# The mixers' output products: plain fp32 weights become split fp32r units

**Profiler page.** How to read it: one execution, slowest core, us unless ns; L and a number is a source line. 1 busy time by engine, 2 the same in 40 slices (tenths; PEclk the granted TensorE clock), 3 DMA queues, 4 the chain that set the end, 5 groups by cost and what they waited for, 6 DMA issues and landing times.

```text
span 1748.7 us, 24006 instructions
## 1 busy us (share of the span) xinstructions
PE 1659.9 (95%) x9104; PEld 1448.4 (83%) x9104; DVE 1353.8 (77%) x1142; ACT 1059.3 (61%) x960; POOL 259.0 (15%) x315
## 2 busy tenths in 40 slices
PE   6979998999899989699999999999999999999996
PEld 6979887999799988588888888888888888888885
DVE  6997456454479766488898998987988988988986
ACT  6545425344446443376776776776777777767774
POOL 2977500000164850000000000000000000000000
PEclk9999998999899999799999999999999999999998
DMA  7433353565444235689999999999999999999992
GB/s 202 153 97 97 110 168 123 191 192 178 136 146 136 87 103 169 216 323 346 359 363 339 356 360 348 359 364 346 351 360 346 352 369 343 355 355 356 352 373 98
DMA packets 236514, 453.78 MB, mean 259 GB/s; under 512 B 12842, under 2 KB 86858, under 8 KB 236442
## 3 DMA queue, kind: packets, MB, share of 16 engines
q1 hardware_dynamic: 235557, 451.51, 73.5%
q0 software_dynamic: 608, 1.21, 0.3%
q10 hardware_dynamic: 277, 0.08, 0.0%
HBM read 451.72 MB, written 1.05 MB: 259 GB/s over the span
## 4 chain that ended last, share of the span: by engine, by line
PE 72%; DVE 14%; POOL 6%; issue 4%; ACT 3%; DMA 1%; SPq 0%; DVEq 0%; ACTq 0%; POOLq 0%
PE bank L1314 21%; PE bank L1316 21%; PE bank L1315 21%; PE bank L1310 6%; DVE conv_acc L1010 3%; DVE raw_lo L867 2%; PE bank L1589 1%; DVE arena L975 1%; DVE unit_lo L1148 1%; POOL arena L509 1%; POOL arena L510 1%; ACT unit_hi L781 1%; ACT raw_hi L577 1%; DMA arena<-in_w_in 1%; DVE arena L964 1%
## 5 line engine op out<-in xcount | busy, mean ns | idle before, releaser
L1148 DVE TENSOR_TENSOR unit_lo<-arena,unit_hi 128x2048 fp32r<-128x2048 f32 x336 | 764.3, 2289 | 126.7 <-ACT unit_hi L781 126.0
L781 ACT ACTIVATE unit_hi<-arena 128x2048 fp32r<-128x2048 f32 x336 | 643.9, 1919 | 214.0 <-PE bank L1316 214.0
L1314 PE MATMUL bank<-unit_hi,picked_hi 128*128 128x512 f32 x896 | 354.5, 396 | 1.7 <-DVE unit_lo L1148 1.6
L1316 PE MATMUL bank<-unit_hi,picked_lo 128*128 128x512 f32 x896 | 349.6, 390 | 0.0
L1315 PE MATMUL bank<-unit_lo,picked_hi 128*128 128x512 f32 x896 | 348.9, 389 | 0.0
L1314 PE MATMUL bank<-hT_hi,raw_hi 128*128 128x256 f32 x960 | 279.8, 291 | 19.3 <-DVE raw_lo L867 12.2
L1315 PE MATMUL bank<-hT_lo,raw_hi 128*128 128x256 f32 x960 | 276.3, 288 | 0.0
L1316 PE MATMUL bank<-hT_hi,raw_lo 128*128 128x256 f32 x960 | 276.2, 288 | 0.0
L867 DVE TENSOR_TENSOR raw_lo<-arena,raw_hi 128x2048 fp32r<-128x2048 f32 x83 | 198.1, 2391 | 100.2 <-ACT raw_hi L577 99.4
L1314 PEld LDWEIGHTS bank<-hT_hi,raw_hi 128*128 128x128 f32 x960 | 189.3, 197 | 22.6 <-issue 13.6
L1314 PEld LDWEIGHTS bank<-unit_hi,picked_hi 128*128 128x128 f32 x896 | 168.2, 188 | 38.2 <-DVE unit_lo L1148 4.6
(11 more groups left out here) (317 smaller groups left out, 1897.5 us busy)
## 6 DMA issues: line engine op xcount, KB each, us to landing
arena<-in_moe_w_gate SPq DMA_DIRECT2D x112, 1024.0 KB, 6.8
arena<-in_moe_w_up SPq DMA_DIRECT2D x112, 1024.0 KB, 7.2
arena<-in_moe_w_down SPq DMA_DIRECT2D x112, 1024.0 KB, 6.7
arena<-in_w_in SPq DMA_DIRECT2D x42, 1024.0 KB, 5.2
arena<-in_ffn_w_gate SPq DMA_DIRECT2D x11, 1024.0 KB, 5.3
arena<-in_ffn_w_up SPq DMA_DIRECT2D x11, 1024.0 KB, 5.3
arena<-in_ffn_w_down SPq DMA_DIRECT2D x11, 1024.0 KB, 5.0
arena<-in_w_o SPq DMA_DIRECT2D x8, 1024.0 KB, 5.0
```

The lines of the kernel that those rows point to most:

```text
L781: act.activation(unit_hi[:, q], unit_raw[:, r], ACT.Copy).then_inc(g["split_hi"], 1)
L1148: dve.tensor_tensor(unit_lo[:, q], unit_raw[:, r], unit_hi[:, q].bitcast(F32), ALU.subtract).then_inc(g["split_lo"], 1)
L1314: pe.matmul(o, lhs_hi, rhs_hi, start=first, stop=False)
L1316: return pe.matmul(o, lhs_lo, rhs_hi, start=False, stop=last)
```

**Old kernel.**

- time before, median of 3 (lowest to highest): 1750.74 us (1749.82 to 1750.83)
- profiled execution, its own time: 1750.76 us
- its span: 1748.7 us
- granted TensorE clock, mean: 0.975
- TensorE matmul busy: 1659.9 us, 95%
- VectorE busy: 1353.8 us, 77%
- ScalarE busy: 1059.3 us, 61%
- chain that ended last: PE 72%, DVE 14%, POOL 6%, issue 4%, ACT 3%
- a block's high part (L577), its low part (L867), mean: 1910 ns, 2391 ns

**Task.**

```python
for l in range(DEPTH):
    h = rmsnorm(x, g_mix[l])
    proj = h @ w_in[l] + b_in[l]
    q, k, v, fz, u, cz, gz = jnp.split(proj, SPLITS, axis=-1)
    att = fox_attention(...)                    # (1, 256, 512)
    ssm = s5_ssm(...)                           # (1, 256, 256), ends in val * sigmoid(gate)
    conv = conformer_conv(...)                  # (1, 256, 256), ends in silu(...)
    gates = jax.nn.sigmoid(gz).reshape(B, L, N_BRANCH, D)
    merged = (gates[:, :, 0] * (att @ w_att_out[l])
              + gates[:, :, 1] * (ssm @ w_ssm_out[l])
              + gates[:, :, 2] * (conv @ w_conv_out[l]))
    x = x + merged @ w_o[l]
    h = rmsnorm(x, g_ffn[l])
    x = x + (swiglu(...) if l % 2 == 0 else moe_swiglu(...))
```

**Modification.** The four output blocks become split blocks U_W to U_W+3. The attention, state and conv results get high and low parts (`att_hi` and so on, laid over other tiles), and TensorE runs `split_product` on them in the order attention, conv, state. The conversions of the blocks are placed in ScalarE's and VectorE's programs. The diff without the declarations of the tiles:

```diff
@@ load order @@
-                load((S_["pe_out"], l * PER["pe_out"] + 3 * i + 3), k_tiles(t["w_att_out"][l][:, c]),
-                     k_tiles(t["w_ssm_out"][l][:, c]), k_tiles(t["w_conv_out"][l][:, c]))
+                load(None, k_tiles(t["w_att_out"][l][:, c]), k_tiles(t["w_ssm_out"][l][:, c]),
+                     k_tiles(t["w_conv_out"][l][:, c]))
@@ ScalarE @@
-                        act.activation(attT[r, j], halves(q)[r, o], ACT.Identity,
+                        act.activation(att_hi[r, j], halves(q)[r, o], ACT.Identity,
...
                 attention_out(l, 1)
+                high_until(m0 + U_W)
                 gate_sigmoids(l, 10, 11)
+                high_until(m0 + U_W + 1)
 
                 act.wait_ge(S_["dve_z"], l * PER["dve_z"] + 2)
                 act.activation(ssm_g[:], ssm_z[:], ACT.Gelu_apprx_tanh).then_inc(S_["act_gelu"], 1)
                 act.wait_ge(S_["dve_ln"], l * PER["dve_ln"] + 3)
                 act.activation(ln_r[:], ln_r[:], ACT.Sqrt).then_inc(S_["act_ln"], 1)
                 gate_sigmoids(l, 11, 12)
+                high_until(m0 + U_W + 2)
                 act.wait_ge(S_["dve_ln"], l * PER["dve_ln"] + 4)
...
                 act.activation(ssm_sig[:], halves(5)[:, :], ACT.Sigmoid).then_inc(S_["act_glu"], 1)
+                act.wait_ge(S_["act_conv"], l * PER["act_conv"] + 2)
+                act.activation(c_hi[:], conv_sig[:], ACT.Copy).then_inc(S_["act_chi"], 1)
+                act.wait_ge(S_["dve_glu"], l + 1)
+                act.activation(z_hi[:], ssm_z[:], ACT.Copy).then_inc(S_["act_zhi"], 1)
 
                 for i in range(4):
+                    high_until(m0 + U_W + 3 + i)
                     act.wait_ge(S_["dve_merge"], l * PER["dve_merge"] + i + 1)
...
-                    high_until(split_at[l] + U_O + i)
+                high_until(m0 + U_O + 3)
@@ VectorE @@
+            def attention_low(l, grp):
+                for q in range(2):
+                    for o in range(2):
+                        rows_, j = slice(64 * o, 64 * o + 64), 2 * grp + q
+                        dve.wait_ge(S_["act_att"], l * PER["act_att"] + 4 * grp + 2 * q + o + 1)
+                        dve.scalar_tensor_tensor(att_lo[rows_, j], halves(q)[rows_, o],
+                                                 cols[rows_, l, QK + 8 + j:QK + 9 + j], att_hi[rows_, j].bitcast(F32),
+                                                 ALU.add, ALU.subtract).then_inc(S_["dve_att"], 1)
...
                 conv_taps(l, 46, 54)
+                attention_low(l, 0)
                 low_until(m0 + U_G + 7)
...
                 low_until(m0 + U_G + 11)
+                attention_low(l, 1)
+                low_until(m0 + U_W)
...
                 ssm_out(l, 1)
+                low_until(m0 + U_W + 1)
                 dve.wait_ge(S_["pe_ln"], l * PER["pe_ln"] + 2)
...
+                low_until(m0 + U_W + 2)
                 dve.wait_ge(S_["act_glu"], l * PER["act_glu"] + 1)
                 step(dve.tensor_tensor(ssm_z[:], halves(4)[:, :], ssm_sig[:], ALU.mult), S_["dve_glu"])
+                dve.wait_ge(S_["act_chi"], l + 1)
+                step(dve.tensor_tensor(c_lo[:], conv_sig[:], c_hi[:].bitcast(F32), ALU.subtract), S_["dve_clo"])
+                dve.wait_ge(S_["act_zhi"], l + 1)
+                step(dve.tensor_tensor(z_lo[:], ssm_z[:], z_hi[:].bitcast(F32), ALU.subtract), S_["dve_zlo"])
 
                 for i in range(4):
...
+                    low_until(m0 + U_W + 3 + i)
                     dve.wait_ge(S_["act_merged"], l * PER["act_merged"] + i + 1)
...
-                    if i:
-                        low_until(split_at[l] + U_O + i - 1)
@@ TensorE @@
-                    wa, ws, wc = unit_at_once(n0 + 1 + i, [(4, 256), (2, 256), (2, 256)])
+                    w_hi, w_lo = split_unit(m0 + U_W + i, 8)
                     if i >= 2:
                         pe.wait_ge(S_["dve_merge"], l * PER["dve_merge"] + i - 1)
-                    for b, (w, r, n) in enumerate(((wa, attT, 4), (ws, ssm_z, 2), (wc, conv_sig, 2))):
+                    for b, k0, n, r_hi, r_lo in ((0, 0, 4, att_hi, att_lo), (2, 6, 2, c_hi, c_lo), (1, 4, 2, z_hi, z_lo)):
+                        if i == 0 and b == 2:
+                            pe.wait_ge(S_["dve_clo"], l + 1)
                         if i == 0 and b == 1:
-                            pe.wait_ge(S_["dve_glu"], l * PER["dve_glu"] + 1)
-                        if i == 0 and b == 2:
-                            pe.wait_ge(S_["act_conv"], l * PER["act_conv"] + 2)
+                            pe.wait_ge(S_["dve_zlo"], l + 1)
                         for a in range(2):
-                            c = a * P
-                            ins = product(halves(b0 + b)[:, a], lambda k: w[:, k, c:c + P], lambda k: r[:, k], n)
-                        ins.then_inc(S_["pe_out"], 1)
+                            c = slice(a * P, (a + 1) * P)
+                            for k in range(n):
+                                ins = split_product(halves(b0 + b)[:, a], w_hi[:, k0 + k, c], w_lo[:, k0 + k, c],
+                                                    r_hi[:, k], r_lo[:, k], k == 0, k == n - 1)
+                        ins.then_inc(g["trunk_used"] if b == 1 else S_["pe_out"], 1)
```

More of the change, by code:

```diff
@@ L122, in hybrid_trunk @@
         small_lo = over("small_lo", [P, KT, 64], F32R, "probsT")
+        att_hi = over("att_hi", [P, AW // P, T], F32R, "attT")
+        att_lo = over("att_lo", [P, AW // P, T], F32R, "qT")
+        z_hi = over("z_hi", [P, 2, T], F32R, "ssm_g")
+        z_lo = over("z_lo", [P, 2, T], F32R, "uT")
+        c_hi = over("c_hi", [P, 2, T], F32R, "conv_acc")
+        c_lo = over("c_lo", [P, 2, T], F32R, "conv_sig")
         hidden_hi = over("hidden_hi", [P, 2, 2, T], F32R, "qT")
@@ L230, in hybrid_trunk @@
                    pe_s=8, dve_max=2, act_exp=16, dve_rs=2, act_p=16, pe_pt=8, act_pt=8, pe_att=4, act_att=8,
-                   dve_conv=62, pe_ln=2, dve_ln=4, act_ln=1, act_conv=2, pe_out=12, dve_merge=4,
+                   dve_conv=62, pe_ln=2, dve_ln=4, act_ln=1, act_conv=2, act_zhi=1, dve_zlo=1, act_chi=1, dve_clo=1, dve_att=8, pe_out=8, dve_merge=4,
                    act_merged=4, dve_merged=4, dve_wo=4,
@@ L258, in load @@
             free_at.append(free)
-        U_U, U_C, U_V, U_Q, U_K, U_G, U_O, U_MIX = 0, 1, 3, 5, 7, 9, 21, 25
+        U_U, U_C, U_V, U_Q, U_K, U_G, U_W, U_O, U_MIX = 0, 1, 3, 5, 7, 9, 21, 25, 29
         N_PAIR = DFF // (2 * P)
@@ L295, in ahead @@
             for l in range(DEPTH):
-                if split_at[l] <= m < split_at[l] + U_O:
-                    return min(m + TRUNK_SPLIT, split_at[l] + U_O) - 1
+                if split_at[l] <= m < split_at[l] + U_W:
+                    return min(m + TRUNK_SPLIT, split_at[l] + U_W) - 1
             return m + TRUNK_SPLIT - 1
@@ L1105, in _ @@
                     dve.wait_ge(S_["act_gate"], l * PER["act_gate"] + 24)
-                    dve.wait_ge(S_["pe_out"], l * PER["pe_out"] + 3 * i + 1)
+                    dve.wait_ge(S_["pe_out"], l * PER["pe_out"] + 2 * i + 1)
                     step(dve.tensor_tensor(m_, halves(b0)[:, :], gt[0], ALU.mult))
-                    dve.wait_ge(S_["pe_out"], l * PER["pe_out"] + 3 * i + 2)
+                    dve.wait_ge(S_["pe_out"], l * PER["pe_out"] + 2 * i + 2)
+                    step(dve.tensor_tensor(rot_tmp[:, 1], halves(b0 + 2)[:, :], gt[2], ALU.mult))
+                    dve.wait_ge(g["trunk_used"], m0 + U_W + i + 1)
                     step(dve.tensor_tensor(rot_tmp[:, 0], halves(b0 + 1)[:, :], gt[1], ALU.mult))
-                    dve.wait_ge(S_["pe_out"], l * PER["pe_out"] + 3 * i + 3)
-                    step(dve.tensor_tensor(rot_tmp[:, 1], halves(b0 + 2)[:, :], gt[2], ALU.mult))
                     step(dve.tensor_tensor(m_, m_, rot_tmp[:, 0], ALU.add))
                     step(dve.tensor_tensor(m_, m_, rot_tmp[:, 1], ALU.add), S_["dve_merge"])
+                    low_until(m0 + U_W + 3 + i)
                     dve.wait_ge(S_["act_merged"], l * PER["act_merged"] + i + 1)
@@ L1355, in mats @@
                 else:
-                    pe.wait_ge(S_["act_att"], l * PER["act_att"] + 4)
+                    pe.wait_ge(S_["dve_att"], l * PER["dve_att"] + 4)
                     pe.wait_ge(S_["act_pt"], l * PER["act_pt"] + 4)
@@ L1497, in _ @@
                     ins.then_inc(S_["pe_glu"], 1)
-                pe.wait_ge(S_["act_att"], l * PER["act_att"] + 8)
+                pe.wait_ge(S_["dve_att"], l * PER["dve_att"] + 8)
                 pe.wait_ge(S_["act_pt"], l * PER["act_pt"] + 8)
```

**After the run.** Change in run time: +0.63%.

| | before | after |
|---|---|---|
| median (lowest to highest) | 1750.28 us (1748.75 to 1750.83) | 1760.99 us (1759.96 to 1761.72) |
| ratio after / before, 95% interval | | 1.0063 (1.005 to 1.0076) |
| span of the profiled execution | 1748.7 us | 1760.0 us |
| VectorE busy | 1353.8 us | 1382.4 us |
| ScalarE busy | 1059.3 us | 1077.1 us |

The change makes the kernel 10.7 us slower. TensorE has less to do and ends later. (One thing the diff above leaves out: TensorE now waits for VectorE's `att_lo` in the two places where it waited for ScalarE's `attT`.

The account below looks back on a forecast made before the run. The prediction took TensorE to set the end in the mixers' last stretch. Per layer -4.6 + 7.3 = +2.7 us, plus 0.7 for low parts ahead of the last scans; two layers +6.8 us, 1757.5 us, range 1747 to 1764.

Parts of the forecast that it names:

- The gain on TensorE: Output products in the mixers' last stretch: 64 products as three fp32r matmuls take 23.0 us, not 27.6; 4.6 us less a layer.
- The wait of TensorE for the conv result's low part: Before the first block's conv product: TensorE stands still about 7.3 us a layer, where it stood still for none.
- main term: Third output weight's load: from the slot's last use at 657.05 to ScalarE's conversion at 663, taken as 6 us.
- The prediction's term for the stretch: Output blocks in each layer: 4.6 us gained on matmuls against 7.3 us of TensorE standing still, +2.7 us.
- the other three terms: Per layer: -4.6 us on the output products, +7.3 us standing still, +0.7 us from low parts ahead of the last scans.
- the attention's low parts delaying the last scans: First attention half: four low parts add some 1.4 us to VectorE ahead of the last scans; half counted, 0.7 us.
- VectorE's backlog behind the blocks: Behind the wait, VectorE has about 6.7 us of work a block against TensorE's 5.8; the small backlog is hidden.
- The named way to the other side: Output weight lands earlier, its conversion hides under the GLU: whole gain stands, -9.2 us, 1741.5 us; chance of faster 0.13.
- the three forecast terms of a layer: Output products -4.6 us, TensorE standing still before the conv product +7.3, attention's low parts ahead of the last scans +0.7.

**Why the time went up, and where the prediction was off.**

The main cause is the place of one conversion in ScalarE's program. The third output block's high part stood ahead of the conv silu and the GLU sigmoid, and its data could only be fetched once TensorE had used the last gate unit. ScalarE waited for that transfer, 5.1 us in layer 0 and 6.0 in layer 1 from the last use to the start of the conversion, and everything behind it waited too, in the end TensorE: 6.3 us in layer 0 and 7.2 in layer 1. With that conversion, ScalarE's half and VectorE's, moved behind the state result's low part, and nothing else changed, the kernel took 1747.6 us in place of 1761.0, and TensorE's wait there was 0.6 us. With only VectorE's half moved it took 1762.5. So the cause is shown by runs: it is ScalarE's half.

Point by point:

- The gain on TensorE, forecast as 4.6 us a layer (0.36 us for three fp32r matmuls in place of 0.432 for one plain product), was right to 0.2 us: 192 matmuls 0.12 us apart are 23.0 us, and the plain ones had taken 27.4 from first start to the first `w_o` product.
- The wait of TensorE for the conv result's low part, forecast as 7.3 us a layer, was right in its cause and nearly in its size (6.3 and 7.2). Its main term, 6 us from the last use of the slot to the conversion, was an allowance over a measured 5; it came out as 5.1 in layer 0 and 6.0 in layer 1.
- Missed: what the idle time does to the clock. The prediction's term for the stretch held the idle time alone. Behind it the granted clock was 0.61 of full speed in layer 0 and 0.52 in layer 1, most of the matmuls started 0.22 us apart in place of 0.12, and 24 of them took 4.5 and 5.1 us in place of 2.9: 3.8 us in both layers together. It is about the distance between the forecast +6.8 us and the measured +10.7; the other three terms were off by +0.4, -0.3 and +0.6 us over both layers. The forecast time was 3.5 us too low and lies in its range because that range was 17 us wide. With the idle time at 0.6 us the clock stayed at 1.00.
- Wrong in mechanism, and near in size by luck: the prediction put 0.7 us a layer on the attention's low parts delaying the last scans, half of 1.4 us of VectorE's time. They took 2.0 us, but the last scan was not delayed: it began 5.3 us ahead of the same gate unit before and after the change, in both layers. Instead the first output block's low part ran beside GpSimd's rotation; one GpSimd step took 3.19 us in place of 1.26, and TensorE waited 5.9 and 6.0 us for GpSimd where it had waited 4.1. A state output 0.5 and 1.0 us shorter gave part back, so +1.2 and +0.8 us stayed. With that low part done later the step was back at 1.26 us and the kernel at 1758.2.
- VectorE's backlog behind the blocks was hidden, as forecast: `w_o` followed at once after the change, and waited 0.3 us only when the blocks ran without the long idle time.
- The named way to the other side was that the weight lands early enough for its conversion to hide under the GLU, and the whole gain of 9.2 us stands. The weight landed after the GLU had ended (667.9 against 665.2 us in layer 1). Nor did the kernels with the waits nearly gone reach that gain: with the third conversion behind the state result, and the first two low parts behind the LayerNorm, the kernel took 1743.4 us against 1748.9 before, 5.5 us less. The four blocks took 24.4 us against the 23.0 of the matmuls alone; the conv's low part still comes a little late (0.4 us) and `w_o` waits 0.3 us, which is about half of the difference.

Cost by cost, the three forecast terms of a layer were -4.6, +7.3 and +0.7; measured from starts they were -4.4, +6.7 or +7.6, +1.6 or +2.2 of lower clock, and +1.2 or +0.8.

**What to carry to other kernels.**

When a plain operand becomes a converted one, ask of each conversion two things: when can its data be there at the earliest, and what stands behind it in the converting engine's program. A conversion that waits for a transfer belongs behind all that feeds the matrix engine sooner. And an idle stretch of TensorE can cost more than itself, by the lower clock behind it: here 1.6 and 2.2 us more behind 6.3 and 7.2 us, some 1.5 us more behind 2.8, and nothing behind 0.6.

Moving work out of one engine's way can put it in another's: the first output block's low part, taken from beside GpSimd, landed in front of the LayerNorm, and with the third block's conversion already moved the kernel became 2.8 us slower (1750.4 us against 1747.6). Look for a place where the engine was idle anyway, here VectorE after the LayerNorm's last step, where it waits for ScalarE's sigmoid: there the kernel took 1743.4 us.

**What the runs showed of the hardware.**

- One VectorE subtraction of 128x2048 with both inputs in SBUF made a GpSimd instruction of 128x512 take 3.19 us in place of 1.26; beside the end of four VectorE instructions that read one input from PSUM it took 1.29. Before the change, too, two GpSimd instructions beside two such subtractions took 3.32 and 3.23 us.
- The state output, plain fp32 behind a wait of 4.1 us, already ran at a granted clock of 0.59 in layer 1 before the change; behind 6.0 us of waiting it ran at 0.71, and was 1 us shorter. So a longer idle time did not mean a longer slow stretch here; the moment at which the clock came back differed from run to run and between the layers.
- A split product of three fp32r matmuls of 256 columns took 0.36 us of TensorE, one plain fp32 product 0.43 us, both at full clock.
